# Three moves in the order of work of a fused decoder layer on eight cores: the norm's root, the bias additions and the state products

## What was changed

The attention's norm was one step, `b_out`: on ScalarE the root (a logarithm, an exponential), on VectorE the two products and a clearing of a bank. Its ScalarE part becomes a step of its own, `b_rsqrt`, which stands one unit sooner, behind the second head's `f_scan`; `b_out`, now on VectorE alone, stands one unit later than before. In the stage of the values, `add_bias(c - 1)` and `turn_keys(c + 1)` change places in VectorE's order. The products of the new states (`state`, TensorE and VectorE) stand behind the sixth early unit where they stood behind the eighth.

```diff
@@ -222,9 +222,9 @@
     for c in range(NCH + 1):
         u = v0 + 1 + min(c, NCH - 1)
         put(u, ("score", c))
-        put(u, ("turn_keys", c + 1))
         if c:
             put(u, ("add_bias", c - 1))
+        put(u, ("turn_keys", c + 1))
     put(v0 + NCH, ("add_bias", NCH))
@@ -258,7 +258,8 @@
         last = h == H - 1
         put(f0 + 3 * h + 2 + last, ("f_scan", h))
         put(f0 + 3 * h + 5 + last, ("f_turn", h))
-    put(f0 + 6, ("b_out", 0))
+    put(f0 + 5, ("b_rsqrt", 0))
+    put(f0 + 7, ("b_out", 0))
     for k in range(KT_N):
         put(f0 + 1 + k, ("gate_mm", k))
@@ -282,7 +283,7 @@
     put(e0 + 1, ("o", 1))
     put(e0 + 3, ("o_sum", 1), ("y", 1))
-    put(e0 + KT_N - 1, ("state", 0))
+    put(e0 + KT_N - 3, ("state", 0))
@@ -923,7 +924,7 @@
-        def b_out(_):
+        def b_rsqrt(_):
             act.wait_ge(s["bsum_t"], 1)
             rsqrt(pairs(rs), sum_own, P, s["brs_ok"])
```

More of the change, by code:

```diff
@@ L979, in _ @@
         part = {f.__name__: f for f in (split, h_own, vb, unit, qk_sq, qk_norm, s_max, z_gates, key_sq, key_sum, a_exp,
-                                        a_copy, b_sq, b_out, f_scan, f_turn, ends, ends_turn, lev_d, window, s_start,
+                                        a_copy, b_sq, b_rsqrt, f_scan, f_turn, ends, ends_turn, lev_d, window, s_start,
                                         o, y)}
```

## The program it belongs to

```python
def mixer_layer(x, c, S0, past_k, past_v, ...):
    mod = jax.nn.silu(c) @ w_ada + b_ada
    shift, scale, gate = jnp.split(mod, 3, axis=-1)
    h = rms_norm(x, norm_w) * (1.0 + scale[:, None]) + shift[:, None]
    qa, fa, ia, ga, za, qb, kb, vb, zb = jnp.split(h @ w_in, splits, axis=-1)   # nine sections of 512
    logf = jnp.log(lb + (1.0 - lb) * jax.nn.sigmoid(fa))       # the gates that are scanned
    k_in = (1.0 - lb) * jax.nn.sigmoid(-fa)
    o_a, S_fin = hgrn2_chunked(qa * DK_A ** -0.5, k_in, ia, logf, S0)
    o_a = rms_norm(o_a * jax.nn.sigmoid(ga), hg_norm_w)
    y_a = o_a * jax.nn.silu(za)
    q, k, v = rms_norm(qb, q_norm_w), rms_norm(kb, k_norm_w), vb
    ...                                                        # past keys and values from the pages
    o_b = diff_attention(q, k_all, v_all, q_pos, k_pos, rel_table, lam)   # softmax(qk + bias), two of them
    o_b = rms_norm(o_b, sub_norm_w) * (1.0 - lambda_init)      # the attention's norm
    y_b = o_b * jax.nn.silu(zb)
    out = jnp.concatenate([y_a, y_b], axis=-1) @ w_out
    return x + gate[:, None] * out, k, v, S_fin
```

## The kernel as it stood

| | before |
|---|---|
| median of 3 runs | 409.83 us (408.08 to 411.12) |
| the profiled execution | 410.02 us |
| its span, slowest core (core 5) | 408.2 us |
| spans of the 8 cores | 397.9 to 408.2 us |
| granted TensorE clock, core 5 and the others | 0.975; 0.979 to 0.990 |
| TensorE busy | 372.4 us (91%) |
| VectorE busy | 191.6 us (47%) |
| ScalarE busy | 143.8 us (35%) |
| ScalarE's table loads | 12, 15.4 us |
| GpSimd busy | 48.9 us (12%) |

### One profiled run, no edit

The page is one execution under the profiler, slowest core; times in us unless marked ns, Lnnn a source line. Parts: engine busy times, 40 slices in busy tenths (PEclk is TensorE's granted clock), DMA queues, the critical chain, the costliest instruction groups (busy, mean ns, idle before and its releaser), DMA issues.

```text
span 408.2 us, 7784 instructions; the slowest of 8 cores (397.9 to 408.2 us)
## 1 busy us (share of the span) xinstructions
PE 372.4 (91%) x3244; PEld 322.2 (79%) x3244; DVE 191.6 (47%) x495; ACT 143.8 (35%) x253; POOL 48.9 (12%) x69
## 2 busy tenths in 40 slices
PE   2799889999989988998999889999977999999995
PEld 1377767899868867887878779888875998999994
DVE  0238466724856732222555551465355477042145
ACT  3337223233412244221332541657576532201010
POOL 0000024530333241432000010000000000000001
PEclk9999899999989998999999999999995999999999
DMA  6999858675876579774656572553210000300262
GB/s 176 282 311 320 282 196 248 213 226 204 259 252 205 163 181 324 224 242 136 201 161 194 183 204 109 178 193 121 88 39 2 0 2 2 134 3 0 56 205 106
DMA packets 22414, 67.60 MB, mean 166 GB/s; under 512 B 3483, under 2 KB 6332, under 8 KB 22345
## 3 DMA queue, kind: packets, MB, share of 16 engines
q1 hardware_dynamic: 15736, 46.77, 36.0%
q0 software_dynamic: 6000, 20.16, 15.5%
q10 hardware_dynamic: 642, 0.15, 0.5%
HBM read 64.34 MB, written 2.73 MB: 164 GB/s over the span
## 4 chain that ended last, share of the span: by engine, by line
PE 63%; ACT 12%; DVE 12%; DMA 7%; issue 4%; SPq 0%; ACTq 0%; DVEq 0%; PEldq 0%
PE proj L1509 10%; PE proj L1522 7%; PE proj L1523 7%; PE proj L1524 7%; ACT L721 3%; PE work L1438 3%; DMA region<-cache_k,idx 2%; PE proj L1417 2%; DVE region L1306 2%; PE work L1439 2%; PE work L1440 2%; PE work L1653 2%; PE work L1600 2%; PE work L1753 2%; DMA raw<-w_in 2%
## 5 line engine op out<-in xcount | busy, mean ns | idle before, releaser
L1522 PE MATMUL proj<-Wh,hT 128*128 128x256 f32 (+1 forms) x288 | 87.2, 303 | 1.9 <-issue 0.8
L1523 PE MATMUL proj<-Wl,hT 128*128 128x256 f32 (+1 forms) x288 | 82.7, 287 | 0.0
L1524 PE MATMUL proj<-Wh,hT 128*128 128x256 f32 (+1 forms) x288 | 82.5, 286 | 0.0
L1509 PEld LDWEIGHTS proj<-yT,raw 128*128 128x128 f32 x512 | 61.0, 190 | 6.9 <-issue 4.1
L1509 PE MATMUL proj<-yT,raw 128*128 128x136 f32 x512 | 64.0, 282 | 2.5 <-DMA raw<-w_in 1.5
L1522 PEld LDWEIGHTS proj<-Wh,hT 128*128 128x128 f32 (+1 forms) x288 | 52.6, 183 | 5.7 <-issue 2.1
L1523 PEld LDWEIGHTS proj<-Wl,hT 128*128 128x128 f32 (+1 forms) x288 | 52.5, 182 | 2.8 <-issue 1.6
L1524 PEld LDWEIGHTS proj<-Wh,hT 128*128 128x128 f32 (+1 forms) x288 | 52.4, 182 | 1.2
L1531 PE MATMUL proj<-hT,Wh 128*128 128x344 f32 (+3 forms) x112 | 38.0, 339 | 1.2 <-DVE Wl L1083 0.8
L1533 PE MATMUL proj<-hT,Wl 128*128 128x344 f32 (+3 forms) x112 | 36.7, 327 | 0.0
L1532 PE MATMUL proj<-hT,Wh 128*128 128x344 f32 (+3 forms) x112 | 36.6, 327 | 0.0
(11 more groups left out here) (264 smaller groups left out, 597.4 us busy)
## 6 DMA issues: line engine op xcount, KB each, us to landing
raw<-w_in SPq DMA_DIRECT2D x37, 512.0 KB
raw<-w_mod SPq DMA_DIRECT2D x16, 512.0 KB
raw<-w_gate SPq DMA_DIRECT2D x8, 512.0 KB
region<-x_pre SPq DMA_DIRECT2D x8, 448.0 KB, 13.2
raw<-w_early SPq DMA_DIRECT2D x8, 384.0 KB
region<-w_keys SPq DMA_DIRECT2D x8, 192.0 KB, 11.7
raw<-w_late SPq DMA_DIRECT2D x2, 512.0 KB
Wh<-up_scratch SPq DMA_DIRECT2D x2, 448.0 KB
```

Source lines behind the costliest of these rows:

```text
L1509: ins = mm(bank[:, 0:OS], left, x, start=(n == 0), stop=(n == len(tiles) - 1))
L1522: mm(out, hT[:, k, 0, tok], wh, start=(k == 0), stop=False)
L1523: mm(out, hT[:, k, 0, tok], wl, start=False, stop=False)
L1524: ins = mm(out, hT[:, k, 1, tok], wh, start=False, stop=(k == KT_N - 1))
```

## Measured

Run time went down by 2.5%.

| | before | after |
|---|---|---|
| median, 4 runs each | 409.88 us (408.08 to 411.12) | 398.75 us (397.6 to 400.5) |
| the profiled execution | 410.02 us | 399.88 us |
| spans of the 8 cores | 397.9 to 408.2 us | 387.7 to 398.1 us |
| granted TensorE clock of the 8 cores | 0.975 to 0.990 | 0.987 to 1.000 |
| ScalarE's table loads, profiled core | 12 | 10 |

The ratio is 0.9749, with a 95% interval of 0.9706 to 0.9791. All ratios here leave out executions in which one die ran slower than the other; three of the experiments were profiled in such an execution, and there only cores whose clock was undisturbed in the stage are read.

The account below looks back on a forecast made before the run. The prediction took the gate chain (sigmoid, logarithm, scan, exponential, product) to decide when TensorE may turn the decayed keys. Terms 6 + 0.8 + 1.5, taken as about 8.5 us, gave 401.3 us, range 397.5 to 405.5 us.

Parts of the forecast that it names:

- The third scan about 6 us sooner, more than the wait: Gate scans, third head: its scan starts about 6 us sooner, more than the 4.1 us TensorE waited, so 4.1 us go.
- The two table loads fall away, the root lies in a wait: Gate scans, ScalarE: behind the second scan the root finds its table loaded and falls into an existing 1.60 us wait.
- VectorE holds the second part back until the products are done: Third head's gates: VectorE takes raw parts in program order, so the second waits for the norm's products; a 2.54 us wait.
- The clock is worth another 4 us if the idle time halved it: Slice from 306 to 316 us: about 8 of its 10 us return at full clock, worth another 4 us.
- 8 us on the slowest core of the profile, but 6 for the slowest of eight, since the others show less clock lost: Gate scans: 8 us less in all on the profiled core, counted as 6 us for the slowest of eight.
- Bias ahead of key turns, 0.8 us: Scores: about 0.6 us of VectorE moves out of the way; TensorE waited 2.4 us in all; 0.8 us counted.
- State products sooner, 1.5 us: Kernel's end: two units sooner, the state updates hide behind longer units while TensorE waited 1.06 us; 1.5 us less.
- The strongest way to the other side: Last head's turns: a later wait takes the whole gain back, the clock falls there instead, time stays near 409 us.

Follow-up runs that it names:

- the turns sooner: Kernel after, with the third head's turns on TensorE put two units ahead; ratio 0.9925 (0.9873 to 0.9976) to the kernel before.

## Afterwards

### Why the prediction was right, and where it was off

The time was foreseen as 401.3 us, faster, within 397.5 to 405.5 us; it was 398.75 us. The direction and the main mechanism were right; the gain of 11.1 us was larger than the 8.5 foreseen, mainly by one term. (The three terms, 6, 0.8 and 1.5 us, add up to 8.3; 8.5 was taken.) The main cause is the one named: the norm's root with its two table loads stood between two parts of the third head's gates and held back the product for which TensorE waited 4.1 us, and the idle time halved the clock behind it. With the move of the root and its products alone the kernel took 400.52 us (ratio 0.9763), and the stage of the gates, 59 to 60 us before, took 51.1 us on seven of eight cores and 51.8 us on one.

- **The third scan about 6 us sooner, more than the wait.** Right. From the start of the attention's square to the table load ahead of the third scan it was 36.1 us on core 5 before and 29.5 us on core 7 after, 6.7 us less, and TensorE then came 2.1 us after the product was done. Nearly all of the 6.7 us are the two loads (2.6 us), the root (1.4 us) and ScalarE's wait for VectorE between them (2.5 us). Which share each would have alone was not run. Only the 4.1 us of the wait could be won directly; most of the rest is slack.
- **The two table loads fall away, the root lies in a wait.** Right: 12 loads became 10, and the root's 1.36 us filled ScalarE's wait of 1.60 us. With the root moved and VectorE's products left in place the stage took 51.1 us as well; with the products moved and the root left it took 56.7 to 57.7 us, and the kernel's time did not change measurably (ratio 0.997, 0.9934 to 1.0006). So it is the root and its loads that cost.
- **VectorE holds the second part back until the products are done.** True of the trace of before, but only because the products waited for the root. Once the root is early, their place does not matter. Putting them behind the second part was not needed.
- **The clock is worth another 4 us if the idle time halved it.** The condition held: with 5.0 to 5.4 us of TensorE's idle time put back into the kernel after, and nothing else, the clock fell to half on all six cores that were read, for 6.8 us on five and 3.4 us on one. The size was about right. Of the 6.8 us at half clock on seven cores of the kernel before, 5.8 to 6.8 us lay behind the wait, worth at most 2.9 to 3.4 us; of the 10.2 us on core 5, the one predicted from, 8.6 us did, worth at most 4.3 us. The Trainium skill, "TensorE: Matmul & The Clock Gate", section "Why this matters for your kernels", advises against idle gaps between bursts of matmuls for this reason; the traces agree. With only the products moved, shorter waits did it too: 1.7 to 2.2 us and a second one of 0.8 to 1.7 us close behind, and on two of six cores the clock had fallen before the second began.
- **8 us on the slowest core of the profile, but 6 for the slowest of eight, since the others show less clock lost.** This is the term that was mis-sized. The cores with a better mean clock had lost it less mostly in other stages: core 5 had three more stretches of 3.4 us at half clock elsewhere, and 3.4 us more here. But all eight waited 4.1 us and all were halved, and all took 7.8 to 8.9 us less in the stage. A mean clock over a whole span was used to discount what one stage loses. Alone, the part was worth 9.7 us (7.5 to 11.8) to the slowest core, and 8.8 us to the mean span of the eight.
- **Bias ahead of key turns, 0.8 us.** Not shown on the slowest core: alone the part gave 0.9996 (0.9962 to 1.003), no difference. The waits of the scores fell by some 0.3 us for a core, within their scatter, since the turned keys then came last. The mean span of the eight cores fell by 1.2 us, more than these waits explain; why is open.
- **State products sooner, 1.5 us.** Right in mechanism: 1.7 to 2.0 us less at the tail where the clock stayed up; alone, the part gave the slowest core a ratio of 0.9897 (0.9819 to 0.9975). Not foreseen: the clock can fall to half for 3.4 us right behind the state products. In the kernel before it did so on four of eight cores and cost 0.1 to 0.3 us. With this part alone it fell on six of eight, and there it took back all but 0.1 us or so; in the kernel after it fell on one. How much of the 1.5 us the slowest core gets is therefore partly luck.
- **The strongest way to the other side**, a later wait that takes the gain back, did not come: TensorE is 93% busy after, and in the stage of the gates no wait of TensorE is over 0.9 us.

The sum of what was measured by stage, 7.8 to 8.9 us in the gates and some 1.8 us at the tail, is about 10 us; the medians differ by 11.1 us and the interval of the ratio says 8.6 to 12.1 us. What is left over is within that.

### What to carry to other kernels

Ask of each short step on a helper engine what table it needs and what waits behind it: a root of 1.4 us held the next scan back by 6.7 us because it stood between two users of another table, and moving it one step in the same program order, behind a user of its own table, made it free. Where TensorE idles for some microseconds once, price the wait together with the half clock that can follow (only the part behind the wait costs time), and read that on each core in that stage, not from the mean clock of a span. When one chain has been made shorter than what waits for it, further shortening (here the place of the products) brings nothing.

### What the runs showed of the hardware

- A switch of ScalarE's function table took 1.28 us of load and next to nothing else: the operation ahead of the load at 290.77 us (core 5, before) ended at 290.75, and the one behind it began at 292.07, 1.30 us after the load's start. The other loads of the kernel before, 12 on each of eight cores, show the same 1.29 to 1.30 us from start to start. The Trainium skill, "ScalarE: Activation LUTs", section "What ACT_TABLE_LOAD costs", puts 1283 ns on the load, with which the trace agrees, and a drain of about 1380 ns on top, 2.66 us in all, which these traces do not show.
- The falls of the granted clock to half that were read closely are of two kinds. The first came in a wait or within 0.8 us of its end: on all eight cores with a wait of 4.1 us, and on all six cores that were read with one of 5.0 to 5.4 us. With 1.7 to 2.2 us and a second wait of 0.8 to 1.7 us close behind, it came on all six cores that were read, on two of them before the second wait began. The second kind came at the tail, right behind the state products (sixteen matmul instructions), with TensorE busy throughout by the profile. With the products in their new place it came on six cores of eight in one kernel, on one in the kernel after and on none in a third (the turns sooner), with the same work in that stage. What decides it was not settled.
- The same halving lasted 6.8 us on seven cores and 10.2 us on the eighth, with a wait of the same 4.1 us. What it cost depended on what waited next: 3.4 us at half clock cost 1.6 to 1.7 us at the tail with the state products in their new place, and 0.1 to 0.3 us in their old one.
